# A macaron decoder trunk on one core: gate and up projections in two halves of 256 tokens for each pair of weight slabs

### What is the reference?

```python
def swiglu(h, w_gu, w_down):
    g, u = jnp.split(h @ w_gu, 2, axis=-1)
    return (jax.nn.silu(g) * u) @ w_down
...
for i in range(DEPTH):                       # DEPTH = 2, D_MODEL = 1024, D_FF = 2816, SEQ = 512
    h = modulate(rmsnorm(x, ffn_norm_w[i, 0]), sh1, sc1)
    x = x + FFN_HALF * g1[:, None, :] * swiglu(h, ffn_w_gu[i, 0], ffn_w_down[i, 0])
    h = modulate(rmsnorm(x, mix_norm_w[i]), shm, scm)
    ...                                      # i = 0: Mamba-2 mixer; i = 1: windowed attention, K/V made before the first FFN
    x = x + gm[:, None, :] * y
    h = modulate(rmsnorm(x, ffn_norm_w[i, 1]), sh2, sc2)
    x = x + FFN_HALF * g2[:, None, :] * swiglu(h, ffn_w_gu[i, 1], ffn_w_down[i, 1])
```

### What was edited?

`use_pair` gets a number of parts. The two places in the FFN blocks pass 2; the others (the first pair of the Mamba-2 projections, the key projection, the query projection) keep 1 and issue what they did. With 2, the loop over the eight tiles and both slabs runs first for tokens 0 to 255 and then for tokens 256 to 511, each matmul streaming 256 columns into its half of the bank. The weight tiles are loaded for each half. The slabs are released at the end of the second half, and the waits for slabs and norm tiles stand in the first half alone.

```diff
--- before.py
+++ after.py
@@ -243,21 +243,23 @@
                               k0 + k == 0, k0 + k == ktiles - 1)
             mm.then_inc(slab_used, 1)
 
-        def use_pair(pe, b4, l, banks, m_hi, m_lo, ready=None):
-
-
-            for k in range(8):
-                if ready is not None:
-                    ready(k)
-                w = slice(k * P, (k + 1) * P)
-                for q in range(2):
-                    s = (l + q) % RING
-                    if k == 0:
-                        pe.wait_ge(w_lo, 4 * b4 + l + q + 1)
-                    mm = product3(banks[q][:, :], w_hi_sb[:, s, w], w_lo_sb[:, s, w], m_hi[:, k, :], m_lo[:, k, :],
-                                  k == 0, k == 7)
-                    if k == 7:
-                        mm.then_inc(slab_used, 1)
+        def use_pair(pe, b4, l, banks, m_hi, m_lo, ready=None, parts=1):
+
+
+            for part in range(parts):
+                t = slice(part * (T // parts), (part + 1) * (T // parts))
+                for k in range(8):
+                    if ready is not None and part == 0:
+                        ready(k)
+                    w = slice(k * P, (k + 1) * P)
+                    for q in range(2):
+                        s = (l + q) % RING
+                        if k == 0 and part == 0:
+                            pe.wait_ge(w_lo, 4 * b4 + l + q + 1)
+                        mm = product3(banks[q][:, t], w_hi_sb[:, s, w], w_lo_sb[:, s, w], m_hi[:, k, t], m_lo[:, k, t],
+                                      k == 0, k == 7)
+                        if k == 7 and part == parts - 1:
+                            mm.then_inc(slab_used, 1)
 
 
 
@@ -451,7 +453,7 @@
                 for u in range(2):
 
                     use_pair(pe, b4, 2 * u, bank[2 * u:2 * u + 2], h_hi, h_lo,
-                             (lambda j: pe.wait_ge(h_lo_ready, 8 * hs + j + 1)) if u == 0 else None)
+                             (lambda j: pe.wait_ge(h_lo_ready, 8 * hs + j + 1)) if u == 0 else None, 2)
                 if part == 1:
                     mod_sum(pe, v)
             ffn_turns(pe, mod0, turn)
```

### What does the profiler show before the change?

How to read it: one execution, slowest core, us unless ns; L and a number is a source line. 1 busy time by engine, 2 the same in 40 slices (tenths; PEclk the granted TensorE clock), 3 DMA queues, 4 the chain that set the end, 5 groups by cost and what they waited for, 6 DMA issues and landing times.

```text
span 2319.9 us, 28648 instructions
## 1 busy us (share of the span) xinstructions
PE 2213.6 (95%) x10166; PEld 1815.2 (78%) x10166; DVE 1217.3 (52%) x1770; ACT 858.6 (37%) x1189; POOL 7.7 (0%) x30
## 2 busy tenths in 40 slices
PE   5999999899999999899999999999998788999998
PEld 3888888687888878688888788888877677888886
DVE  6555465677878763554545563333324765333322
ACT  4333221345444542433321244433223654344322
POOL 0000000000000000000000000000000000000000
PEclk8999999999999999999999999999999999999999
DMA  7555466211221113455546522233322012322331
GB/s 281 192 188 191 161 222 225 86 55 55 75 70 63 64 46 109 136 185 177 192 172 233 184 67 97 90 102 107 100 90 73 1 37 73 108 91 90 105 104 64
DMA packets 76383, 276.08 MB, mean 119 GB/s; under 512 B 8608, under 2 KB 9120, under 8 KB 76192
## 3 DMA queue, kind: packets, MB, share of 16 engines
q1 hardware_dynamic: 76320, 275.29, 34.9%
HBM read 273.16 MB, written 2.10 MB: 119 GB/s over the span
## 4 chain that ended last, share of the span: by engine, by line
PE 90%; DVE 6%; issue 2%; ACT 1%; DMA 0%; DVEq 0%; ACTq 0%; SPq 0%
PE bank L230 27%; PE bank L232 27%; PE bank L231 27%; PE bank L285 2%; PE bank L543 1%; PE bank L531 1%; PE bank L547 1%; DVE stat L1138 1%; DVE probs L1134 1%; DVE tmp L345 1%; PE bank L608 1%; DVE mod_acc L277 1%; PE bank L551 0%; DVE probs L1158 0%; DVE h_lo L338 0%
## 5 line engine op out<-in xcount | busy, mean ns | idle before, releaser
L230 PE MATMUL bank<-h_hi,w_hi_sb 128*128 128x512 f32 x1856 | 733.9, 395 | 29.7 <-DVE h_lo L338 24.5
L232 PE MATMUL bank<-h_hi,w_lo_sb 128*128 128x512 f32 x1856 | 727.9, 392 | 0.0
L231 PE MATMUL bank<-h_lo,w_hi_sb 128*128 128x512 f32 x1856 | 727.8, 392 | 0.0
L225 DVE TENSOR_TENSOR w_lo_sb<-raw,w_hi_sb 128x1024 fp32r<-128x1024 f32 x356 | 419.9, 1197 | 153.2 <-ACT w_hi_sb L220 150.2
L230 PEld LDWEIGHTS bank<-h_hi,w_hi_sb 128*128 128x128 f32 x1856 | 352.0, 190 | 109.6 <-issue 27.0
L231 PEld LDWEIGHTS bank<-h_lo,w_hi_sb 128*128 128x128 f32 x1856 | 351.9, 190 | 75.2 <-issue 1.7
L232 PEld LDWEIGHTS bank<-h_hi,w_lo_sb 128*128 128x128 f32 x1856 | 351.5, 189 | 74.1
L220 ACT ACTIVATE w_hi_sb<-raw 128x1024 fp32r<-128x1024 f32 x356 | 353.1, 1032 | 92.8 <-PE bank L232 85.0
L488 DVE TENSOR_TENSOR tmp<-tmp,bank 128x512 f32<-128x512 f32 x88 | 60.6, 688 | 422.9 <-ACT tmp L470 252.9
L232 PE MATMUL bank<-a_hi,w_lo_sb 128*128 128x512 f32 x704 | 279.5, 397 | 0.0
L230 PE MATMUL bank<-a_hi,w_hi_sb 128*128 128x512 f32 x704 | 278.6, 396 | 0.0
(11 more groups left out here) (199 smaller groups left out, 1960.4 us busy)
## 6 DMA issues: line engine op xcount, KB each, us to landing
raw<-w_stream SPq DMA_DIRECT2D x356, 512.0 KB, 4.3
mod_raw<-w_mod SPq DMA_DIRECT2D x144, 512.0 KB, 4.4
first_mod<-w_mod SPq DMA_DIRECT2D x16, 512.0 KB, 14.1
x_trunk<-x_in SPq DMA_DIRECT2D x1, 2048.0 KB, 9.6
trunk_out<-x_trunk SPq DMA_DIRECT2D x8, 256.0 KB, 2.1
att_rows<-att_rows_in SPq DMA_DIRECT2D x1, 136.0 KB, 3.1
wdt<-w_dt SPq DMA_DIRECT2D x1, 128.0 KB, 2.2
cols<-cols_in SPq DMA_DIRECT2D x1, 125.0 KB, 2.1
```

What stands on the lines that cost most here:

```text
L225: nc.vector.tensor_tensor(w_lo_sb[:, s, 0:width], raw[:, s, 0:width], w_hi_sb[:, s, 0:width], ALU.subtract).then_inc(w_lo, 1)
L230: nc.tensor.matmul(ps, s_hi, m_hi, start=start, stop=False)
L231: nc.tensor.matmul(ps, s_hi, m_lo, start=False, stop=False)
L232: return nc.tensor.matmul(ps, s_lo, m_hi, start=False, stop=stop)
```

### How fast was the old version?

| | |
|---|---|
| time, median of 3 runs | 2319.55 us (2317.45 to 2321.84) |
| profiled execution, its span | 2319.9 us |
| TensorE matmul (PE) | 2213.6 us, 95%, 10166 instructions |
| TensorE weight load (PEld) | 1815.2 us, 78%, 10166 instructions |
| VectorE (DVE) | 1217.3 us, 52% |
| ScalarE (ACT) | 858.6 us, 37% |
| DMA | 276.08 MB, mean 119 GB/s |
| chain of waits that ended last | PE 90%, DVE 6%, issue 2%, ACT 1% |
| mean granted TensorE clock | 0.978 |

### What did the forecast say?

TensorE's instruction pace was taken to bound the gate/up pairs. 2320 us before, +25 for 256-column products and +9 for block starts gave 2354 us, range 2316 to 2400, with 0.10 faster, 0.10 the same, 0.80 slower.

### What happened to the run time?

Slower: a run takes 2.6% more time than it did.

The changed kernel takes 2379.03 us (median of 4 runs, 2376.74 to 2381.36) against 2318.64 us before on the same chip (4 runs, 2317.45 to 2321.84): +60.4 us, ratio 1.0257, 95% interval 1.0242 to 1.0271. It is slower. The two profiled executions are 2375.0 and 2319.9 us long, 55.1 us apart: the one is the fastest run of its kernel, the other the slowest.

A forecast was written before the change was run, and what follows sets the result against it.

The forecast's parts named there:

- What bounds the stretch: Gate/up pairs: TensorE, 95% of the span, never idles; VectorE, ScalarE and weight transfers have slack, so only its instruction pace matters.
- the price of a 256-column product: Gate/up pairs: a 256-column product takes 0.116 us, two take 0.232 against 0.226; over 4224 products, +25 us.
- The +59 us given beside it: Gate/up pairs: upper case of the product cost, 0.120 us (0.107 + 0.013) for each 256-column product.
- The rival of the forecast: Gate/up products: 0.013 us belongs to long streams only, 256 columns cost the loader's 0.111; 2312 us; faster was given 0.10.
- the one above 2400 us: Gate/up products: load and stream do not overlap fully at equal length, kernel above 2400 us; no separate chance given.
- The start of a block: First pair of three blocks: second half comes behind the last h_lo tile, ending near 56.9 instead of 54.0; +9 us.
- the main term: Gate/up pairs: doubling 4224 products into 8448 of 256 columns, each with its own weight load, costs +25 us.

### Why the forecast of a slower kernel held, and its sum fell short

**What bounds the stretch: right.** The forecast said that only TensorE's pace matters in the gate/up pairs. The four gate/up stretches grew by 15.12, 15.12, 14.03 and 16.12 us, 60.39 in sum, and the median of the kernel by 60.4 us. VectorE and ScalarE only waited longer. That TensorE never idles there was nearly right: in each of the first two blocks it had waited once for weights, 2.2 us in all, and that wait comes up again below.

**The main cause.** One product, with its own weight load, costs its columns at 2.4 GHz and 13.3 ns more, and the change makes two products out of one. Steps at full clock are 0.2267 us for 512 columns, 0.1733 for 384 and 0.1200 for 256, each 13.3 ns over columns / 2.4 GHz. Doubling 4224 products costs 4224 x 0.0133 = 56.1 us, 93% of the loss. It does not hang on the order: with the two halves of each weight tile side by side instead of in two sweeps, the kernel was still 52.6 us slower than before.

**The step that failed: the price of a 256-column product.** The forecast took 0.116 us, between a floor of 0.111 that it read off 128-column products with a fully busy loader, and 0.107 + 0.013 = 0.120. At the full clock it was 0.1200 throughout. The term was put at +25 us and measured +56 us. The +59 us given beside it, for 0.120, was the right case; the 3 us over come from 0.226 for a 512-column product, which is 0.2267. The floor is real but does not bind at 256 columns. It showed again with parts of 384 and 128 tokens: 128-column products came every 0.11 us, and the kernel took 2580.7 us. In these rows the longer of the two limits sets the step, and no row stood behind a value halfway between them. That 2379 us lie inside the forecast's range of 2316 to 2400 us is owed to the width of the range and a little to luck: the products were put 31 us too low and the starts of the blocks, below, 5 us too high. The rival of the forecast, that the 13 ns belong to long streams only (2312 us), falls with the 384 and 256 column steps. So does the one above 2400 us, that load and stream do not overlap fully at equal length: the step of 256 columns has the same 13.3 ns as those of 384 and 512.

**Load against product: open.** With the loads of two products in three narrowed to 64 weight columns, leaving out the low products of the other 64 output features, the split kernel took 2357.6 us. Its third block was 5.3 us shorter, of a loss of 14.0. With 32 columns it was 2356.3 us, hardly less. The same narrowing on unsplit 512-column products made the kernel slower, 2333.2 against 2318.7 us, and its third block 2.9 us longer. These are single runs, and a narrowed product also writes fewer output rows, so the part that the load has at 256 columns is not shown. Making loads shorter does not remove the cost, which is on average 10.6 to 16.1 ns a product in all shapes of 256 columns and more, and no run separates what it consists of.

The Trainium skill (TensorE: Matmul & The Clock Gate, Wait — 56ns, not 53.3ns?) states, for back-to-back matmuls, a start-to-start time of columns / 2.4 GHz and about 2.5 ns. The trace disagrees for this float32r stream of one load per product: 0.1200 us at 256 columns, not 0.109. By that rule the change would cost 4224 x 2.5 ns = 10.6 us, an estimate; the measurement decides.

**The start of a block: right in kind, too large.** The forecast put +3 us on each of three blocks, since the second half of the first pair has to come behind the last norm tile. It measured 1.1, 1.1 and 2.1 us, 4.3 in all instead of 9. How late the first pair ends was read right: in the first block near 57.1 us, after 54.0 before. With only the first pairs split, the blocks grew by 2.06, 2.06, 0.61 and 2.79 us; the third, whose norm is ready early, shows the bare price of 48 products. Two things were missed. The +3 us held the pair's own 0.64 us, which the main term counted already. And in the first two blocks TensorE had stood in the second pair, ahead of its up slab, until VectorE had written that slab's low weights, which took up part of the delay. The timeline before, TensorE and then VectorE:

```profile
55.78 0.50 PE L230 MATMUL bank<-h_hi,w_hi_sb 128*128 128x512 f32 x1 [0.95 <-DVE w_lo_sb L225]
...
54.51 1.22 DVE L225 TENSOR_TENSOR w_lo_sb<-raw,w_hi_sb 128x1024 fp32r<-128x1024 f32 x1
```

In the changed kernel that subtraction ends at 54.47 + 1.22 = 55.69, and TensorE, late in its first pair, no longer waits for it. The lists of TensorE's waits show it gone: 2.2 us in two places before, none after.

### What carries over to other kernels?

Where TensorE runs without gaps, count products as well as columns: splitting a stream costs a fixed term for each extra product, read as the step between starts less columns over the clock, and here it came to 6% on top of the columns at 512 and 12.5% at 256. Take that residue as a cost per product until a row at another width says otherwise, and use the floor of the narrow products only where it is above columns plus residue. Do not read a fully busy weight loader as the limit: here its share was 100% at 256 columns with whole loads and with two in three half as wide. When work moves behind a late producer, look at what the next piece already waited for, since that wait swallows part of the delay.

### What was not expected of the hardware?

- Narrower weights made 512-column products slower. With 64 of 128 weight columns in two products of three the mean step rose from 226.7 to 242.36 / 1056 = 229.5 ns, while at 256 columns it fell from 120.0 to 248.20 / 2112 = 117.5 ns. The trace names no cause.
- The clock stayed at 2.4 GHz through short bursts. In the first pair of the changed kernel it came up from 1.2 GHz near 45.5 us; just before, TensorE was busy for 1.70 of 1.70 us. After that TensorE waited for the norm between bursts and was busy for 2.83 of 4.20 us, and the granted clock was 1.00 all the same:

```profile
43.50:45.20 1.70, 1.70 (x9) 1.61 (x8) 1.66 (x3) 0.97 (x2) 0.00 (x0) 0.50 0.00 0
45.80:50.00 4.20, 2.83 (x19) 2.21 (x19) 4.00 (x7) 2.42 (x4) 0.00 (x0) 1.00 0.00 0
```

```profile
45.12 0.41 PE L232 MATMUL bank<-h_hi,w_lo_sb 128*128 128x256 f32 x1
45.33 0.44 PE L230 MATMUL bank<-h_hi,w_hi_sb 128*128 128x256 f32 x1
45.62 0.28 PE L231 MATMUL bank<-h_lo,w_hi_sb 128*128 128x256 f32 x1
45.73 0.28 PE L232 MATMUL bank<-h_hi,w_lo_sb 128*128 128x256 f32 x1
...
46.78 0.39 PE L230 MATMUL bank<-h_hi,w_hi_sb 128*128 128x256 f32 x1 [0.42 <-DVE h_lo L340]
```

Steps of 0.21 us, which is 256 columns at 1.2 GHz with nothing on top, become steps of 0.11 to 0.12 us at 45.6. At the low clock the extra 13.3 ns cannot be seen.
